# Four DMA pieces of a weight sum moved behind a row fetch, in a fused two-block forward pass

## The chip, the cores and the metric

The kernel runs on one core of a Trainium2 chip. The metric is the device time of one launch in microseconds (us), the median of several runs. Engines are named TensorE (matmul), VectorE, ScalarE, GpSimd and SyncE; GpSimd and SyncE here do little else than issue DMAs. In the profile they are PE (PEld for its weight loads), DVE, ACT, POOL and SP.

## What is computed

The reference is a first block (attention, recurrence and gating mixers over 512 tokens of width 1024) and then a second block of two layers, on 512 latent tokens and 256 context tokens. Each layer of the second block is a mixer (Fourier, differential attention, neighbourhood attention, gated MLP) and a feed-forward with a convolution over the tokens. The part around the change, cut to what matters:

```python
m_lat = split(silu(c) @ w_ada[li] + b_ada[li], 6)          # modulation, also for the context
...
x   = x   + m_lat[2] * (y  @ w_out[li])
ctx = ctx + m_ctx[2] * (yc @ w_out[li])
h  = rms_norm(x,   g_ffn[li]) * (1 + m_lat[4]) + m_lat[3]
x  = x + m_lat[5] * conv_ffn(h, ffn_up[li], ffn_conv[li], ffn_conv_b[li], ffn_down[li])
# conv_ffn: z = h @ w_up; depthwise conv of 3 taps over tokens; g, v = split(z); (silu(g) * v) @ w_down
```

## The kernel before

**Products.** Every fp32 product is made of three passes over parts rounded to a shorter format: high x high, high x low and low x high (`three_products`, L237 to L239). So each unit of weights (128 x 1024) is split on the chip: ScalarE writes the high part (`split_high`, L559), VectorE the rest (`split_low`, L567).

**Weights.** SyncE streams units into a ring of four slots (`stream_weights`), one DMA of 512 KB a unit, as `unit_used` frees a slot. In the rise (the product with `ffn_up`) of the first layer there are 44 units, 0 to 43; behind units 5 to 35 a further unit with a part of `w_ada` for the second layer is loaded, which VectorE multiplies with the rows of silu(c) (`modulate`, L582).

**Sums of weights.** The falls (products with `ffn_down`) and the second rise are done with seven products instead of eight of half the size (Strassen-Winograd), for which sums of weight blocks are needed: s1, s2, s3 and s4, made of the stored blocks a11, a12, a21 and a22. They are made by DMAs from DRAM to DRAM which GpSimd issues (`sum_blocks`): a copy, in 2 pieces for a fall, then an accumulating DMA, in 4 pieces. For a fall that is 24 pieces:

s1 <- a21, s1 += a22, s3 <- a21, s3 += a11, s2 <- s1, s2 += a11, s4 <- s2, s4 += a12.

Without `first` each piece waits until the one before it has landed. With `first` only the first piece of a group waits for that, and piece n of a group waits until `first + n + 1` units of the phase are done by TensorE, so that one piece goes with each unit; the call returns the number with which the next group goes on. SyncE waits for all 24 sums of the first fall before it loads the first unit of that fall, with the rise nearly over.

**Order of GpSimd's queue around the change.** An engine's instructions run in order. In the mixer (`mixers`, layer 0) GpSimd waits until the attention scores are made, fetches x back and issues the 24 pieces of `fall0`. Then, in `feed_forward`, it waits for the norm's first column sum (`stat`) and issues the fetch of the conditioning rows (L2796), c for the latents and for the context on all 128 partitions, 1024 KB, into the free end of `hidden`. It waits for `rows_ready`, stores the rows after SiLU to DRAM (L2808) and issues the 36 pieces of the second rise's sums (`rise`), with `first` = 3. At the end of the rise it fetches the first half of the stored rows for the fall (L2948), where VectorE uses them at L3015.

**The other engines there.** ScalarE and VectorE make the norm of x and of the context (L488 to L510). TensorE takes the products of units 0 and 1 while the norm is being made (`open_latents`, `open_context`, L670 and L673). Then ScalarE waits for the fetch and takes SiLU of the rows (L2803, `rows_ready`), and only behind it splits unit 2. VectorE waits for `rows_ready` before its first work of the rise (L2922), the convolution taps of unit 0 (L2878, L2883). Behind the first tap comes the low part of unit 2 (L567), on which TensorE's unit 2 waits. The SiLU of the gate is L2849 and the product of gate and value L2894.

```python
pool.wait_ge(start.sem, start.base + 1)
rows_in.up(pool.dma_start(rows_up[:, 0:2], c_rows), 16)
...
act.wait_ge(rows_in.sem, rows_in.n)
rows_ready.up(act.activation(rows_up[:, 0:2], rows_up[:, 0:2], ACT.Silu))
...
dve.wait_ge(rows_ready.sem, rows_ready.n)
```

Of the kernel before, what the change touches and what calls it, by code (L numbers as in the profile page):

```python
# [183 lines left out]
def start_phase(K):  # L184
    for s in K.signals.values():
        s.base = s.n
# [151 lines left out]
def block_rows(K, group, name):  # L338

    stored, sums = K.blocks[group]  # L340
    return stored[STORED.index(name)] if name in STORED else sums[SUMMED.index(name)]


def sum_blocks(K, pool, group, to, name, add, pieces, first=None):

    done, made = K.signals["unit_done"], K.signals["sums_made" if group == "rise" else "fall_sums_made"]
    count = K.blocks[group][1].shape[1]  # L350
    for n in range(pieces):
        rows = lambda x: block_rows(K, group, x)[n * count // pieces:(n + 1) * count // pieces].rearrange(
            "t (q f) c -> (t q) (f c)", f=4)
        if made.n and (n == 0 or first is None):
            pool.wait_ge(made.sem, made.n)
        if first is not None:
            pool.wait_ge(done.sem, done.base + first + n + 1)
        if add:
            made.up(pool.dma_start(rows(to), rows(name), accum_op=ALU.add, max_dma_last_dim=8192), 16)
        else:  # L360
            made.up(pool.dma_start(rows(to), rows(name)), 16)
    return n + 1 if first is None else first + pieces
# [2396 lines left out]
def entries(count, behind):  # L2759

    return [n + sum(m < n for m in behind) for n in range(count + RING + 1)]


def feed_forward(K, layer, sums, c_rows):
# [10 lines left out]
    with ExitStack() as ctx:  # L2775
# [13 lines left out]
        if c_rows is not None:  # L2789
# [3 lines left out]
            @K.block.gpsimd  # L2793
            def _(pool):
                pool.wait_ge(start.sem, start.base + 1)
                rows_in.up(pool.dma_start(rows_up[:, 0:2], c_rows), 16)  # L2796

        waits = modulated_norm(K, layer, 1, with_ctx, h, hid[:, 0:KD, :], hid[:, KD, :], sums, warm=0 if with_ctx else 2)
        if c_rows is not None:
            @K.block.scalar  # L2800
            def _(act):
                act.wait_ge(rows_in.sem, rows_in.n)
                rows_ready.up(act.activation(rows_up[:, 0:2], rows_up[:, 0:2], ACT.Silu))  # L2803

            @K.block.gpsimd
            def _(pool):
                pool.wait_ge(rows_ready.sem, rows_ready.n)
                rows_out.up(pool.dma_start(K.silu_rows, rows_up[:, 0:2]), 16)  # L2808
                n = sum_blocks(K, pool, "rise", "s1", "a21", False, 3, 3)
                n = sum_blocks(K, pool, "rise", "s3", "a21", False, 3, n)  # L2810
                n = sum_blocks(K, pool, "rise", "s1", "a22", True, 6, n)
                n = sum_blocks(K, pool, "rise", "s3", "a11", True, 6, n)
                n = sum_blocks(K, pool, "rise", "s2", "s1", False, 3, n)
                n = sum_blocks(K, pool, "rise", "s2", "a11", True, 6, n)
                n = sum_blocks(K, pool, "rise", "s4", "s2", False, 3, n)
                sum_blocks(K, pool, "rise", "s4", "a12", True, 6, n)
            K.entries, K.loop_first = entries(2 * KF, UP_MODS), 2
# [1010 lines left out]
def mixers(K, layer, ctx_out, dram, sums, plain):  # L3828
    late, tables = K.loaded_late, K.signals["loaded_tables"]
    with ExitStack() as ctx:  # L3830
# [11 lines left out]
        with ExitStack() as rope_room:  # L3842
# [12 lines left out]
            @K.block.gpsimd  # L3855
            def _(pool):
                pool.wait_ge(stat.sem, stat.n)
                tables.up(pool.dma_start(rope[:, :, :], dram["rope"]), 16)
# [64 lines left out]
        @K.block.gpsimd  # L3923
        def _(pool):
            pool.wait_ge(K.unit_done.sem, all_projected)
            late.up(pool.dma_start(dft[:, :, :], dram["dft"]), 16)
            for table, src in ((ws[:, :, :], dram["gmlp_ws"][:, layer]),
                               (bias[:, :, :, :], dram["na_bias"][:, layer])):
                tables.up(pool.dma_start(table, src), 16)
            pool.wait_ge(scored.sem, all_scored)  # L3930
            w = S + C if ctx_out else S
            K.signals["x_back"].up(pool.dma_start(K.xT[:, :, 0:w], K.x_apart[:, :, 0:w]), 16)
            group = f"fall{layer}"
            sum_blocks(K, pool, group, "s1", "a21", False, 2)
            sum_blocks(K, pool, group, "s1", "a22", True, 4)
            sum_blocks(K, pool, group, "s3", "a21", False, 2)
            sum_blocks(K, pool, group, "s3", "a11", True, 4)
            sum_blocks(K, pool, group, "s2", "s1", False, 2)
            sum_blocks(K, pool, group, "s2", "a11", True, 4)
            sum_blocks(K, pool, group, "s4", "s2", False, 2)  # L3940
            sum_blocks(K, pool, group, "s4", "a12", True, 4)
        start_phase(K)

        @K.block.vector
# [228 lines left out]
```

## Time and profile before

| | |
|---|---|
| median of 3 runs | 2046.46 us (2035.87 to 2050.81) |
| the profiled execution's own time | 2047.51 us |
| its span | 2045.7 us |
| TensorE busy | 1969.7 us (96%) |
| VectorE busy | 1388.8 us (68%) |
| ScalarE busy | 844.3 us (41%) |
| GpSimd busy | 143.4 us (7%) |
| DMA: ring loads (queue q1) | 199.78 MB, 30.3% of 16 engines' span |
| DMA: GpSimd's (queue q0) | 128.22 MB, 23.3% |

The times in all rows are from one profiled execution, in us from the start of its span. Matmuls are pipelined and their ends are modelled, so that successive ones overlap in the rows. A wait in brackets behind a row is the idle time of the engine ahead of that instruction, with what ended it. The duration of a DMA instruction on GpSimd is the time to issue it, not to move the data.

### The profile page before, as it was taken

The page shows a single profiled execution, that of the slowest core. Times are in us where ns is not written, and L with a number is a line of the kernel's source. Part 1 is how long each engine was busy: PE and PEld are TensorE (multiplying, and loading weights), DVE is VectorE, ACT ScalarE, POOL GpSimd, SP SyncE. Part 2 cuts the span into 40 slices and gives each one's busy share as a digit, 9 for nine tenths or more (in the row PEclk, how much of TensorE's full clock was granted, in tenths as well). Part 3 has the DMA queues.
Part 4 walks back from the last instruction along what each step waited for, and adds up shares of the span by engine and source line. Part 5 has one row for each costly group of instructions (what it writes and reads, how often), then busy time and mean ns, then how long its engine had stood idle before and what let it go on. Part 6 is the DMA issues. An engine that isn't in the chain of part 4 may idle for free.

```text
span 2045.7 us, 31490 instructions
## 1 busy us (share of the span) xinstructions
PE 1969.7 (96%) x12385; PEld 1667.0 (81%) x12385; DVE 1388.8 (68%) x2227; ACT 844.3 (41%) x1332; POOL 143.4 (7%) x240
## 2 busy tenths in 40 slices
PE   8999999999999899979999999999999899999999
PEld 6777776577788778768888889997788786999999
DVE  6764424656448584568887768787468657688997
ACT  5621113744346543321111124444346445566754
POOL 0001000000030010000000000000040100000000
PEclk9989999999999999989999999999999999999999
DMA  5223135522362457658898844554362767855564
GB/s 195 72 62 103 56 103 195 197 87 82 132 178 77 186 131 176 168 186 282 220 270 216 264 117 133 176 165 135 133 186 67 206 183 229 223 186 184 180 202 160
DMA packets 92255, 332.62 MB, mean 163 GB/s; under 512 B 9872, under 2 KB 10896, under 8 KB 85088
## 3 DMA queue, kind: packets, MB, share of 16 engines
q1 hardware_dynamic: 73952, 199.78, 30.3%
q0 software_dynamic: 16656, 128.22, 23.3%
q10 hardware_dynamic: 1520, 2.85, 0.4%
q8 instruction: 89, 1.46, 0.3%
q14 instruction: 38, 0.31, 0.0%
HBM read 315.60 MB, written 99.09 MB: 203 GB/s over the span
## 4 chain that ended last, share of the span: by engine, by line
PE 78%; DMA 9%; DVE 8%; ACT 4%; issue 2%; ACTq 0%; POOL 0%; DVEq 0%
PE psum L237 21%; PE psum L239 20%; PE psum L238 20%; DMA fall_sums<-in_w_fall 7%; PE psum L896 3%; PE psum L857 2%; PE psum L884 2%; DMA fall_sums<-fall_sums 1%; PE psum L670 1%; PE psum L2221 1%; PE psum L1597 1%; PE psum L2093 1%; PE psum L245 1%; PE psum L1623 1%; PE psum L1615 1%
## 5 line engine op out<-in xcount | busy, mean ns | idle before, releaser
L237 PE MATMUL psum<-h_high,unit_high 128*128 128x512 f32 (+2 forms) x1548 | 539.5, 349 | 24.8 <-DVE unit_low L567 13.7
L239 PE MATMUL psum<-h_high,unit_low 128*128 128x512 f32 (+2 forms) x1548 | 526.0, 340 | 0.0
L238 PE MATMUL psum<-h_low,unit_high 128*128 128x512 f32 (+2 forms) x1548 | 525.4, 339 | 0.0
L237 PEld LDWEIGHTS psum<-h_high,unit_high 128*128 128x128 f32 x1548 | 294.0, 190 | 62.4 <-DVE unit_low L567 13.9
L239 PEld LDWEIGHTS psum<-h_high,unit_low 128*128 128x128 f32 x1548 | 293.4, 190 | 30.4
L238 PEld LDWEIGHTS psum<-h_low,unit_high 128*128 128x128 f32 x1548 | 294.3, 190 | 28.8 <-issue 2.4
L559 ACT CAST unit_high<-ring 128x1024 fp32r<-128x1024 f32 x111 | 116.1, 1046 | 248.1 <-PE psum L239 248.1
L567 DVE TENSOR_TENSOR unit_low<-ring,unit_high 128x1024 fp32r<-128x1024 f32 x111 | 135.4, 1220 | 61.8 <-ACT unit_high L559 61.8
L969 ACT ACTIVATE probs<-psum,neg_max 128x768 f32<-128x768 f32 (+4 forms) x136 | 98.6, 728 | 127.8 <-DVE neg_max L928 115.6
L928 DVE TENSOR_REDUCE neg_max<-psum 128x1 f32<-128x768 f32 (+4 forms) x136 | 97.3, 739 | 22.9 <-PE psum L857 21.8
L2878 DVE TENSOR_SCALAR conv_out<-psum,parameters 128x512 f32<-128x512 f32 x88 | 55.5, 672 | 78.4 <-PE psum L239 63.8
L2883 DVE SCALAR_TENSOR_TENSOR conv_out<-psum,parameters,conv_out 128x511 f32<-128x511 f32 (+1 forms) x176 | 100.3, 612 | 10.2 <-DVE conv_out L2878 4.3
L896 PE MATMUL psum<-v,turned 128*128 128x64 f32 x784 | 99.6, 271 | 0.5 <-DVE v L946 0.5
L896 PEld LDWEIGHTS psum<-v,turned 128*128 128x128 f32 x784 | 96.6, 194 | 3.7 <-issue 2.2
L237 PE MATMUL psum<-y_high,unit_high 128*128 128x512 f32 (+1 forms) x256 | 94.0, 367 | 0.0
L239 PE MATMUL psum<-y_high,unit_low 128*128 128x512 f32 (+1 forms) x256 | 93.5, 365 | 0.0
L238 PE MATMUL psum<-y_low,unit_high 128*128 128x512 f32 (+1 forms) x256 | 93.2, 364 | 0.0
L237 PE MATMUL psum<-unit_high,h_high 128*128 128x512 f32 x176 | 77.2, 438 | 0.0
L3001 ACT CAST unit_high<-ring 128x1024 fp32r<-128x1024 f32 (+1 forms) x41 | 40.0, 976 | 86.7 <-PE psum L239 86.7
L3248 ACT CAST more_units_high<-ring 128x1024 fp32r<-128x1024 f32 (+1 forms) x56 | 57.3, 1024 | 33.5 <-PE psum L239 31.3
L237 PE MATMUL psum<-totals_high,more_units_high 128*128 128x256 f32 x248 | 70.3, 283 | 0.7 <-DVE xT L3310 0.7
L3248 ACT CAST unit_high<-ring 128x1024 fp32r<-128x1024 f32 (+1 forms) x55 | 56.0, 1018 | 35.8 <-PE psum L239 26.3
(512 smaller groups left out, 4096.9 us busy)
## 6 DMA issues: line engine op xcount, KB each, us to landing
ring<-in_w_units SPq DMA_DIRECT2D x237, 512.0 KB, 4.3
ring<-fall_sums SPq DMA_DIRECT2D x40, 512.0 KB, 3.7
fall_sums<-in_w_fall POOLq DMA_DIRECT2D x24, 768.0 KB, 7.0
block_sums<-in_w_blocks POOLq DMA_DIRECT2D x24, 768.0 KB, 9.0
ring<-block_sums SPq DMA_DIRECT2D x36, 512.0 KB, 3.6
ring<-in_w_fall SPq DMA_DIRECT2D x30, 512.0 KB, 3.7
ring<-in_w_blocks SPq DMA_DIRECT2D x27, 512.0 KB, 4.3
stacked_heads<-head_parts POOLq DMA_DIRECT2D x48, 192.0 KB, 4.9
```

The source lines that it names most:

```text
L237: pe.matmul(out, lh, rh, start=first, stop=False, skip_group_check=True)
L238: pe.matmul(out, lh, rl, start=False, stop=False, skip_group_check=True)
L239: return pe.matmul(out, ll, rh, start=False, stop=last, skip_group_check=True)
L559: act.copy(K.w_high[:, (K.unit + j) % 2], source).then_inc(K.high_split.sem, 1)
L567: dve.tensor_tensor(K.w_low[:, q % 2], K.ring[:, e % RING], K.w_high[:, q % 2].bitcast(F32), ALU.subtract).then_inc(K.unit_used.sem, 1)
L857: mm = pe.matmul(score_tile(t, c, c0, c0 + w), lhs, rhs, start=(g == 0), stop=(g == len(group) - 1), skip_group_check=len(group) > 1)
L896: mm = pe.matmul(K.ps[6][:, 0:HD], turned[:, t % 2, b * P:b * P + P], items[t]["v"](tile), start=(b == 0), stop=(b == len(tiles) - 1))
L928: max_ready.up(dve.reduce_max(neg_max[:, t, c:c + 1], score_tile(t, c, 0, kw), AX, negate=True))
L969: exped.up(act.activation(probs[:, t % depth, c, 0:kw], score_tile(t, c, 0, kw), ACT.Exp, bias=neg_max[:, t, c:c + 1], accum_out=row_sum[: ...
L2878: ins = dve.tensor_scalar(t(j, c0, c0 + w), bank[:, 0:w], column(wc + 44), column(bc), ALU.mult, ALU.add)
L2883: ins = dve.scalar_tensor_tensor(part, bank[:, src:src + w - 1], column(wc + 88 * (tap - 1)), part, ALU.mult, ALU.add)
L3248: act.copy(room(n)[0][:, 0:width(n)], K.ring[:, e % RING, 0:width(n)]).then_inc(K.high_split.sem, 1)
```

## The change

The four accumulating pieces of s4 += a12 of the first fall leave the mixer's queue of GpSimd and go behind the fetch of the rows and the store of their SiLU, as the first group of those that go with the units of the rise. They take the numbers 3 to 6, and the 36 pieces of `rise` go on from 7, four units later than before. The second layer keeps the old order.

```diff
--- before.py
+++ after.py
@@ -2806,7 +2806,8 @@
             def _(pool):
                 pool.wait_ge(rows_ready.sem, rows_ready.n)
                 rows_out.up(pool.dma_start(K.silu_rows, rows_up[:, 0:2]), 16)
-                n = sum_blocks(K, pool, "rise", "s1", "a21", False, 3, 3)
+                n = sum_blocks(K, pool, "fall0", "s4", "a12", True, 4, 3)
+                n = sum_blocks(K, pool, "rise", "s1", "a21", False, 3, n)
                 n = sum_blocks(K, pool, "rise", "s3", "a21", False, 3, n)
                 n = sum_blocks(K, pool, "rise", "s1", "a22", True, 6, n)
                 n = sum_blocks(K, pool, "rise", "s3", "a11", True, 6, n)
@@ -3938,7 +3939,8 @@
             sum_blocks(K, pool, group, "s2", "s1", False, 2)
             sum_blocks(K, pool, group, "s2", "a11", True, 4)
             sum_blocks(K, pool, group, "s4", "s2", False, 2)
-            sum_blocks(K, pool, group, "s4", "a12", True, 4)
+            if layer:
+                sum_blocks(K, pool, group, "s4", "a12", True, 4)
         start_phase(K)
```

## Rows read from the trace of the kernel before

**Rows 1.** The page, chain that ended last, shares of the span by line.

```profile
PE psum L237 21%; PE psum L239 20%; PE psum L238 20%; DMA fall_sums<-in_w_fall 7%; PE psum L896 3%; PE psum L857 2%; PE psum L884 2%; DMA fall_sums<-fall_sums 1%; PE psum L670 1%; PE psum L2221 1%; PE psum L1597 1%; PE psum L2093 1%; PE psum L245 1%; PE psum L1623 1%; PE psum L1615 1%
```

**Rows 2.** The same chain in order of time, 690 to 930: start, us, what.

```profile
696.60 12.44 DMA fall_sums<-in_w_fall
...
869.90 8.45 DMA hidden<-in_c_rows
878.37 1.92 ACT hidden L2803
```

**Rows 3.** Waits in 840 to 900: us in total, times, longest.

```profile
DVE conv_out L2878 <- ACT hidden L2803: 14.5, 1, 14.5
...
PE psum L237 <- DVE unit_low L567: 13.7, 1, 13.7
```

**Rows 4.** By stretches: us; busy PE, PEld, DVE, ACT, POOL; PEclk, DMA share, GB/s.

```profile
869.10:882.76 13.66, 0.00 (x0) 0.00 (x1) 2.45 (x4) 2.84 (x2) 1.92 (x3) 0.66 0.60 172
882.76:893.20 10.44, 10.44 (x49) 8.95 (x50) 7.68 (x12) 1.78 (x2) 0.00 (x0) 0.79 0.43 137
893.20:901.53 8.33, 8.33 (x51) 7.33 (x49) 4.67 (x7) 1.90 (x2) 0.00 (x0) 1.00 0.25 84
901.53:1240.00 338.47, 337.80 (x1947) 297.65 (x1946) 267.37 (x405) 65.39 (x66) 25.21 (x36) 1.00 0.79 223
```

**Rows 5.** Timeline of GpSimd, 830 to 1300.

```profile
847.92 0.82 POOL L359 DMA_DIRECT2D fall_sums<-in_w_fall  x1 [7.22 <-DMA fall_sums<-fall_sums]
...
869.38 0.80 POOL L359 DMA_DIRECT2D fall_sums<-in_w_fall  x1 [6.95 <-DMA fall_sums<-in_w_fall]
...
1193.65 0.80 POOL L359 DMA_DIRECT2D block_sums<-in_w_blocks  x1 [7.54 <-PE psum L239]
1240.98 0.58 POOL L2948 DMA_DIRECT2D conv_out<-silu_rows  x1 [46.53 <-DVE hidden L2894]
```

**Rows 6.** Timeline of TensorE, 865 to 912.

```profile
864.80 1.47 PE L670 MATMUL psum<-h_low,unit_high 128*128 128x256 f32 x8
...
868.82 0.28 PE L239 MATMUL psum<-h_high,unit_low 128*128 128x256 f32 x1
882.76 0.80 PE L237 MATMUL psum<-h_high,unit_high 128*128 128x512 f32 x1 [13.67 <-DVE unit_low L567]
...
883.78 0.63 PE L239 MATMUL psum<-h_high,unit_low 128*128 128x512 f32 x1
...
887.38 0.39 PE L239 MATMUL psum<-h_high,unit_low 128*128 128x512 f32 x1
...
893.20 0.40 PE L237 MATMUL psum<-h_high,unit_high 128*128 128x512 f32 x1
```

**Rows 7.** Timelines of ScalarE and of VectorE, 847 to 890.

```profile
847.42 0.69 ACT L488 ACTIVATE hidden<-psum,scalars 128x512 f32<-128x512 f32 x1 [0.71 <-PE psum L476]
...
863.25 1.28 ACT L2803 ACT_TABLE_LOAD   x1
...
880.31 1.26 DVE L2878 TENSOR_SCALAR conv_out<-psum,parameters 128x512 f32<-128x512 f32 x2 [14.48 <-ACT hidden L2803]
881.49 1.22 DVE L567 TENSOR_TENSOR unit_low<-ring,unit_high 128x1024 fp32r<-128x1024 f32 x1
...
889.37 1.22 DVE L567 TENSOR_TENSOR unit_low<-ring,unit_high 128x1024 fp32r<-128x1024 f32 x1
```

**Rows 8.** Landings: block_sums in 900 to 1240; fall_sums, whole span; the page's L2948.

```profile
DMA to landing us min/median/max: 6.4/8.9/10.3
...
DMA to landing us min/median/max: 2.5/5.4/15.6
...
conv_out<-silu_rows POOLq DMA_DIRECT2D x1, 512.0 KB, 4.7
```

**Rows 9.** VectorE: splits in 840 to 1300; first use of the fall's rows.

```profile
L567 DVE TENSOR_TENSOR unit_low<-ring,unit_high x45: 1212/1217/1224, 846.8 to 1238.6; 128x1024 fp32r<-128x1024 f32 x45
...
1251.95 1.22 DVE L3015 SCALAR_TENSOR_TENSOR ring<-ring,conv_out 128x1024 f32<-128x1024 f32 x1
```

## The prediction

> **What bounds the kernel now.** I read the page first: TensorE is busy 96% of the span, yet the chain that ended last gives 7% of it to the transfers of the fall's weight sums, and 1% more in the part of them that copies sums [rows 1]. A DMA chain can set the end only where TensorE runs dry behind it, so the next view was that chain in order of time. It shows a run of GpSimd transfers from 696.60 to 869.38, each released by the landing of the one before, then the fetch of the conditioning rows (8.45 us), then SiLU on ScalarE, then VectorE, then TensorE at 882.76 [rows 2]. The view of waits gives the same link from the other side: in 840 to 900 us TensorE waited once for 13.7 us, on VectorE, which had waited 14.5 us for ScalarE's SiLU [rows 3]. The table by stretches says that this is the only hole here: no matmul in 869.10 to 882.76, 10.44 us for the unit after it at a granted clock of 0.79, 8.33 us for the next at 1.00, and then TensorE busy 337.80 of 338.47 us until the rise ends [rows 4]. So the bound is TensorE everywhere around the change except in one hole of 13.66 us and a slow unit behind it.
>
> Why the hole exists: GpSimd issues in order. All 24 pieces of the first fall's sums stand ahead of the fetch, and each but the first waits for the landing before it. The fetch itself waits only for the first column sum of the norm and was free to go when that sum was ready: ScalarE, which waits for the same signal, took it at 847.42 [rows 7]. It went at 869.90 instead, behind the last four pieces (the first at 847.92, the last at 869.38) [rows 2, 5].
>
> **The change part by part.**
>
> *Removed ahead of the fetch.* Four accumulating pieces, three of 768 KB and one of 512 KB. In GpSimd's order the fetch now follows the second piece of s4 <- s2, behind which GpSimd was idle from 840.70 on (847.92 less the 7.22 us that it waited) [rows 5], and then waits for the column sum. I take 847.7 for its issue, 847.42 plus 0.3 us for the signal's way to GpSimd, an estimate (one of 6 us would do no harm). With the 8.45 us that it took beside a piece [rows 2] it lands at 856.2; with the longest landing of any transfer of the sums, 15.6 us [rows 8], it lands at 863.3.
>
> *What is late next.* ScalarE. It works on the norm and loads the SiLU table from 863.25, for 1.28 us [rows 7]. So SiLU starts at 864.53 instead of 878.37, which is 13.84 us earlier, and even the slowest fetch is in time by 1.2 us. Everything behind SiLU moves by 13.84 us if nothing else holds it:
> - VectorE's first convolution tap goes from 880.31 to 866.47; it also needs unit 0 from TensorE, which ends at 864.80 + 1.47 = 866.27 [rows 6], 0.2 us early.
> - The split of unit 2 ends at 881.49 + 1.22 - 13.84 = 868.87 [rows 7]; TensorE's last matmul of unit 1 (256 columns) starts at 868.82 and ends at 869.10 by the trace's model; the pipeline takes the next one before that end, and 0.12 us behind the start (unit 3's 48 matmuls take 8.33 us, so 512 and 256 columns average 0.17, and the shorter has a third of the pair's 0.35) it could start unit 2 at 868.94 [rows 4, 6]. The two meet within 0.1 us, so the hole closes fully: unit 2 starts at 868.94 instead of 882.76, 13.82 us earlier.
> - Unit 2 then runs right behind busy matmuls. In the trace a matmul of 512 columns takes 0.63 us behind the hole (1.2 GHz) and 0.39 us from 887 on (2.4 GHz), and the stretch has a granted clock of 0.79, the next one 1.00 [rows 4, 6]. Without the hole I take the 8.33 us of unit 3 in place of 10.44 us: 2.11 us more.
> - The split of unit 3 is the next test: it ends at 889.37 + 1.22 - 13.84 = 876.75 [rows 7], and unit 3 is wanted at 868.94 + 8.33 = 877.27. Cover 0.5 us; if VectorE's chain slips by more, TensorE waits for the excess, up to some 2 us if unit 2 gains nothing.
>
> Unit 3 starts at 877.27 instead of 893.20 [rows 6]: **15.93 us** gained.
>
> *Added in the rise.* The same four pieces, now issued when units 3 to 6 are done, and every one of the 36 pieces of the rise four units later; the last is then issued at 1193.65 + 4 x 8.33 = 1226.98 on the clock of before [rows 5]. The four cost GpSimd 0.80 us each to issue, on an engine that waits on TensorE there. For the DMA rings the stretch merely changes which piece stands beside which unit: 36 such pieces went by with landings of 6.4 to 10.3 us while TensorE kept busy as said [rows 4, 8]. The last four are issued when units 39 to 42 are done, where no modulation units are loaded any more. I cost them at nothing; bounds: 0 from that row, and 4 x 0.80 = 3.2 us if each issue held VectorE up and VectorE had no slack. Below nothing I see no way, since TensorE has nothing left to gain there.
>
> *Waits that come later.* The first fall's loads need all 24 sums. The last is now issued at the end of unit 6, three units behind 901.53 [rows 4], so at 926.5, and lands at 937 or so, while the fall begins only at the rise's end near 1240. The rise's sums are read in the second feed-forward, behind a whole fall and a whole mixer. The second layer keeps its 24 pieces ahead of its norm and fetches no rows behind them, so it moves as a whole.
>
> One rule speaks against the added part. The row first: beside 36 GpSimd issues the split of a unit on VectorE (two inputs in SBUF) took 1.212 to 1.224 us each in 45 units, those without a piece beside them among the 45 [rows 9]. The Trainium skill, page "GPSIMD Engine Reference", section "Specifications", says that GpSimd shares its way into SBUF with VectorE, with contention when the VectorE instruction has two SBUF inputs. By that rule four more issues could cost VectorE up to their own length and the sum would be 12.7 us gained in place of 15.9; the trace does not agree that such a cost is there.
>
> **The sum.** Against the profiled execution's own 2047.51 us (span 2045.7): 2047.51 - 15.93 = 2031.6 us. It lies 1.05 us above the median of the runs, 2046.46; by the median the sum is 2030.5. I take 2031.0, a gain of 0.76%.
>
> **The rivals.**
>
> 1. *The head keeps a wait.* VectorE, ScalarE or the port takes over from the fetch: the two covers above are 0.1 and 0.5 us. For it: these thin covers. Against: the same instructions ran back to back on VectorE in the trace without another wait, so their times are known. Price: the 2.11 us of the slow unit, or the 3.2 us of the issues, or both: 2033.1 to 2036.3, say 2034.
>
> 2. *More than the hole.* The three runs of before span 14.9 us, from 2035.87 to 2050.81. If that spread comes from the length of the landing chain (up to 12.44 us a piece, 172.8 us in all from 696.60 to 869.38 [rows 2, 5]), the change removes it too and the time stays near 2031. If it comes from elsewhere, it stays, and the fastest run gives 2035.87 - 15.93 = 2020; a median among such runs would be near 2024. The first is the simpler reading, since up to 15 us of a longer chain would now be hidden ahead of the fetch.
>
> 3. *Given back at the end of the rise, and slower.* The fetch of the rows for the fall stands in GpSimd's queue behind the shifted pieces. Before, it had 46.5 us free ahead of it, went at 1240.98, took 4.7 us [rows 5, 8] and was first used at 1251.95 by VectorE [rows 9], ahead of the split for the next unit, so a late one stops TensorE. If four pieces drain one behind the other from 1202 on, a landing above (1251.95 - 4.7 - 1202) / 4 = 11.3 us each begins to cost, and above 15.3 us each it costs more than the 15.93 us gained. At the longest landing in the trace, 15.6 us, the fetch lands at 1269.1, 17.1 us late: 2047.51 - 15.93 + 17.1 = 2048.7. Against: the 36 pieces there landed in 8.9 us in the middle and 10.3 at most [rows 8], and a unit beside which nothing but its own load runs has a DMA share of 0.25 [rows 4], which is what the last units of the rise would be like.
>
> 4. *It does not do what it says*: the fetch still waits, since the signal that it waits for comes late. It would have to come after 864.53 - 8.45 = 856.1 to cost anything; ScalarE saw it at 847.42 [rows 7]. Price: 2047.5 at most.
>
> **How the numbers follow.** Forecast 0.63, rival 1 0.13, rival 2 with the spread from elsewhere 0.17, rival 3 0.03, rival 4 0.04. A measurement of this kernel can tell about 1% from no change, which is 2026.0 and below here, or 2066.9 and above. The forecast and rival 1 lie within 1%, rival 2 partly beyond: rival 4 within it, rival 3 mostly: faster 0.18, same 0.80, slower 0.02. The range runs from 2021 (rival 2) to 2037 (rival 1 with both prices); it leaves out the far end of rival 2, and rivals 3 and 4. The forecast's own range is 2029 to 2034.
>
> **What would show it.** Right: the fetch issued some 22 us earlier and done before ScalarE's table load ends; SiLU directly behind the table load; no TensorE wait above 1 us between 840 and 900; unit 2 in about 8.3 us at a granted clock of 1.00; the four pieces at the ends of units 3 to 6, and an unbroken TensorE until the rise ends. Wrong: a TensorE wait of several us on the split of unit 2 or 3; a clock still low in unit 2; TensorE idle in the last four units or VectorE waiting for the rows of the fall; a span that moves by much else than 15.9 us.

## The result, and the profile after

The changed kernel took 2038.96 us in the median of 20 runs (2024.56 to 2051.18), the kernel before 2047.75 us in 20 (2035.87 to 2061.61). The ratio is 0.9954, 95% interval 0.9936 to 0.9972: 9.4 us faster, by 5.7 to 13.1. The forecast was 15.9 us and a time of 2021 to 2037, so the direction was right, the size too large, and the time lies 2 us above the range. The profiled execution of the changed kernel took 2024.56 us, 23 us less than that of before: a larger gain in this one pair of executions than in the medians. Why they differ is the subject of what follows.

The page, chain that ended last, shares of the span by engine, before and then after: the DMA entries of [rows 1] are gone, and TensorE has 85% where it had 78%.

```profile
PE 78%; DMA 9%; DVE 8%; ACT 4%; issue 2%; ACTq 0%; POOL 0%; DVEq 0%
PE 85%; DVE 8%; ACT 4%; issue 2%; ACTq 0%; DVEq 0%
```

Timeline of GpSimd in the changed kernel, to be read against [rows 5]: start, us to issue, and in brackets the idle time ahead with what ended it.

```profile
838.47 0.50 POOL L361 DMA_DIRECT2D fall_sums<-fall_sums  x1 [7.89 <-DMA fall_sums<-fall_sums]
845.08 0.56 POOL L2796 DMA_DIRECT2D hidden<-in_c_rows  x1 [6.11 <-PE psum L476]
864.19 0.54 POOL L2808 DMA_DIRECT2D silu_rows<-hidden  x1 [18.55 <-ACT hidden L2803]
883.83 0.83 POOL L359 DMA_DIRECT2D fall_sums<-in_w_fall  x1 [19.10 <-PE psum L239]
...
908.23 0.80 POOL L359 DMA_DIRECT2D fall_sums<-in_w_fall  x1 [7.42 <-PE psum L239]
916.45 0.53 POOL L361 DMA_DIRECT2D block_sums<-in_w_blocks  x1 [7.42 <-PE psum L239]
...
1203.91 0.80 POOL L359 DMA_DIRECT2D block_sums<-in_w_blocks  x1 [7.42 <-PE psum L239]
1217.78 0.58 POOL L2949 DMA_DIRECT2D conv_out<-silu_rows  x1 [13.07 <-DVE hidden L2895]
```

The fetch now waits for a matmul of the norm, not for a transfer, and goes 0.26 us behind ScalarE's read of the same sum (844.82 below). The four pieces go with units 3 to 6, and the last piece of the rise still leaves 13 us free ahead of the rows for the fall.

ScalarE and VectorE, against [rows 7]:

```profile
844.82 0.69 ACT L488 ACTIVATE hidden<-psum,scalars 128x512 f32<-128x512 f32 x1 [0.70 <-PE psum L476]
...
860.68 1.28 ACT L2803 ACT_TABLE_LOAD   x1
861.98 1.92 ACT L2803 ACTIVATE hidden<-hidden 128x2048 f32<-128x2048 f32 x1
```

```profile
863.93 1.26 DVE L2879 TENSOR_SCALAR conv_out<-psum,parameters 128x512 f32<-128x512 f32 x2 [0.68 <-ACT hidden L2803]
865.11 1.22 DVE L567 TENSOR_TENSOR unit_low<-ring,unit_high 128x1024 fp32r<-128x1024 f32 x1
```

SiLU has no bracket: it stands directly behind the table load, since the rows had long landed. TensorE (against [rows 6]) goes from unit 1 to unit 2 without a wait. Unit 2 takes 8.53 us, from 866.38 to the start of unit 3 at 874.91, and the stretches (against [rows 4]) give it a granted clock of 1.00:

```profile
866.24 0.28 PE L239 MATMUL psum<-h_high,unit_low 128*128 128x256 f32 x1
866.38 0.50 PE L237 MATMUL psum<-h_high,unit_high 128*128 128x512 f32 x1
...
874.91 0.40 PE L237 MATMUL psum<-h_high,unit_high 128*128 128x512 f32 x1
```

```profile
866.50:874.90 8.40, 8.40 (x49) 7.34 (x49) 7.56 (x12) 1.79 (x2) 0.00 (x0) 1.00 0.37 126
874.90:883.10 8.20, 8.20 (x50) 7.20 (x49) 4.68 (x7) 1.90 (x2) 0.00 (x0) 1.00 0.43 129
883.10:1217.00 333.90, 333.22 (x1948) 293.45 (x1947) 267.57 (x405) 65.64 (x66) 28.53 (x40) 1.00 0.85 235
```

In this pair of executions everything around the change happened as forecast, to within 0.3 us. What the pair could not show is whether the hole of 13.7 us is there in every execution.

### The profile page after: what moved, and what is told of

It reads as the page before. It is cut to its first block, busy times and chain, and to the rows that moved or that the text cites. A ratio compares the mean times of both kernels' runs of the same rounds, so it can differ in the third digit from the quotient of the medians.

```text
span 2022.8 us, 31491 instructions
## 1 busy us (share of the span) xinstructions
PE 1956.9 (97%) x12385; PEld 1656.3 (82%) x12385; DVE 1389.3 (69%) x2227; ACT 846.5 (42%) x1332; POOL 143.8 (7%) x240
## 4 chain that ended last, share of the span: by engine, by line
PE 85%; DVE 8%; ACT 4%; issue 2%; ACTq 0%; DVEq 0%
PE psum L237 22%; PE psum L239 22%; PE psum L238 21%; PE psum L896 3%; PE psum L884 2%; PE psum L857 2%; PE psum L670 2%; PE psum L2221 1%; PE psum L245 1%; PE psum L2093 1%; PE psum L1597 1%; PE psum L2627 1%; PE psum L673 1%; PE psum L1623 1%; DVE neg_max L928 1%
## 5 line engine op out<-in xcount | busy, mean ns | idle before, releaser
L237 PE MATMUL psum<-h_high,unit_high 128*128 128x512 f32 (+2 forms) x1548 | 533.6, 345 | 12.4 <-DVE unit_low L1470 4.8
L2884 DVE SCALAR_TENSOR_TENSOR conv_out<-psum,parameters,conv_out 128x511 f32<-128x511 f32 (+1 forms) x176 | 100.4, 612 | 10.2 <-DVE conv_out L2879 4.3
L3002 ACT CAST unit_high<-ring 128x1024 fp32r<-128x1024 f32 (+1 forms) x41 | 40.1, 978 | 86.7 <-PE psum L239 86.6
L3254 DVE TENSOR_TENSOR more_units_low<-ring,more_units_high 128x1024 fp32r<-128x1024 f32 (+1 forms) x56 | 66.6, 1194 | 9.6 <-ACT more_units_high L3249 9.4
```

Source lines behind the costliest of these rows:

```text
L237: pe.matmul(out, lh, rh, start=first, stop=False, skip_group_check=True)
L2884: ins = dve.scalar_tensor_tensor(part, bank[:, src:src + w - 1], column(wc + 88 * (tap - 1)), part, ALU.mult, ALU.add)
L3254: dve.tensor_tensor(lower, K.ring[:, (first + n) % RING, 0:width(n)], upper.bitcast(F32), ALU.subtract).then_inc(K.unit_used.sem, 1)
```

## The experiments

All ratios are to the kernel before, in the same job on the same chip. For every profiled execution I read the same things: the time from the first piece of the fall's sums (L361) to the norm's first column sum as ScalarE reads it (L488), TensorE's wait ahead of unit 2, the time from the first piece to the start of unit 3, and what lies before and behind.

**Is the hole always there, is the gain given back, do the moved pieces cost something?** Four kernels. `b1` is the kernel before, `a1` the changed one. Theories A, B and C are set out in what was expected of these two.

> The kernel before once more, unchanged, for what differs between two executions of one program. Theory A (the hole was of usual length in the profiled execution; the missing 6 us are scatter of the granted clock elsewhere): TensorE's wait ahead of unit 2 is 12 to 15 us again, and the ratio to before is 1.000 within 0.004. Theory B (the profiled execution had an unusually long chain of landings): the wait is 4 to 10 us here.

> The changed kernel once more. Theory A: no TensorE wait above 1 us around unit 2, the stretch from the norm's first column sum to the start of unit 3 is 15.9 us shorter than in b1, and what else differs between the spans lies where the granted clock differs. Theory B: the stretch is only 6 to 12 us shorter than in b1. Theory C (the gain is given back later): the stretch is 15.9 us shorter, and a later one, in the rise or behind it, is 4 to 8 us longer at the same clock. Ratio to before by all of them near 0.995.

In `act_fetch` all 24 pieces stay, and only the fetch leaves GpSimd's queue:

```diff
+                K.behind_stat(act)        # finish_norm, ScalarE, behind the first rstd
...
-                rows_in.up(pool.dma_start(rows_up[:, 0:2], c_rows), 16)
+                K.signals["rows_early"].up(act.dma_start(rows_up[:, 0:2], c_rows), 16)
```

> The fetch of the rows alone moves, to ScalarE's queue behind the first column sum; all 24 pieces stay where they were, and the rise keeps its 36 pieces at units 3 to 38. It closes the hole without the added pieces. Theories A and B: the same time as a1, ratio about 0.995. Theory C, with the moved pieces as the place where the gain is given back: 4 to 8 us faster than a1.

In `hole_kept` the pieces are moved and the hole is kept open:

```diff
                 pool.wait_ge(start.sem, start.base + 1)
+                pool.wait_ge(K.unit_done.sem, K.unit_done.base + 2)
                 rows_in.up(pool.dma_start(rows_up[:, 0:2], c_rows), 16)
```

> The changed kernel with the fetch also waiting until TensorE has done unit 1, which opens the hole again with the pieces still moved. TensorE's wait: done at about 869, fetch 5 to 8.5 us, SiLU 1.9, tap and split 2.5, so 10 to 13.5 us. Theories A and B: within 0.3% of before, and the stretch from the column sum to unit 3 as in before or some 3 us shorter. Theory C: 4 to 8 us slower than before, with the excess in the rise.

Measured: b1 1.0007 (0.9978 to 1.0037), a1 0.9951 (0.9922 to 0.9981), act_fetch 0.9946 (0.9916 to 0.9976), hole_kept 0.9994 (0.9964 to 1.0024). So the hole closed without the moved pieces gains as much as with them, and with a hole kept open they cost nothing, each to within some 6 us. act_fetch has no wait of TensorE ahead of unit 2. The profiles say more exactly what the moved pieces cost in the rise. From the start of unit 3 to the fetch of the rows for the fall it is 1223.15 - 875.37 = 347.78 us in a1, and 1240.98 - 893.20 = 347.78 us in the kernel before [rows 5, 6]. The two rows of a1:

```profile
875.37 0.40 PE L237 MATMUL psum<-h_high,unit_high 128*128 128x512 f32 x1
...
1223.15 0.58 POOL L2949 DMA_DIRECT2D conv_out<-silu_rows  x1 [13.19 <-DVE hidden L2895]
```

Theory C in the form "the rise gives it back" falls. But the profile of b1 did not show the hole of 12 to 15 us that theory A expected. Waits in 820 to 900 of b1, and below in hole_kept, where the kernel itself keeps the wait:

```profile
PE psum L237 <- DVE unit_low L567: 7.3, 1, 7.3
```

```profile
PE psum L237 <- DVE unit_low L567: 10.0, 1, 10.0
```

Theory B, a shorter chain of transfers, was wrong too: 172.0 us from first piece to fetch in b1, 173.3 in the execution of before. It was TensorE that came later, its column sum 156.3 us behind the first piece instead of 150.8. The stretches say why. First b1 around its first piece (702.0), then before around its own (696.6):

```profile
695.00:700.00 5.00, 3.73 (x17) 3.54 (x18) 2.07 (x5) 2.60 (x7) 0.00 (x0) 0.63 0.57 239
700.00:705.00 5.00, 4.31 (x21) 4.01 (x21) 1.73 (x6) 1.28 (x5) 1.04 (x2) 0.50 0.50 157
705.00:710.00 5.00, 5.00 (x12) 2.77 (x12) 1.32 (x5) 0.99 (x2) 0.00 (x0) 0.50 1.04 447
```

```profile
690.00:695.00 5.00, 3.38 (x29) 2.98 (x28) 3.02 (x7) 3.75 (x10) 0.00 (x0) 1.00 0.91 370
695.00:700.00 5.00, 4.07 (x25) 2.90 (x25) 2.78 (x10) 1.69 (x6) 1.04 (x2) 1.00 0.63 210
700.00:705.00 5.00, 4.33 (x29) 2.92 (x27) 1.79 (x5) 1.72 (x3) 0.00 (x0) 1.00 0.98 423
```

The column before the last two is the granted clock: the same part of the program ran for some 10 us at 0.50 (1.2 GHz) in b1 and at 1.00 in before. Here is the whole stretch from the first piece to the column sum, before and then b1. TensorE does the same 895 matmuls and is busy 5.57 us longer:

```profile
696.60:847.42 150.82, 142.05 (x895) 118.42 (x896) 85.62 (x194) 57.12 (x122) 13.78 (x21) 0.99 0.68 183
702.00:858.30 156.30, 147.62 (x895) 122.38 (x896) 85.73 (x193) 57.14 (x123) 14.61 (x22) 0.95 0.68 180
```

The chain of transfers was not longer at the lower clock. That gave theory D: unit 2 starts at the later of two chains, and the hole is their difference.

**Does delay on TensorE's path vanish in the hole?** `before_delay` and `after_delay` put idle matmuls ahead of the column sum:

```diff
             pe.wait_ge(K.signals["added"].sem, ready)
+            if n == 0 and K.delay:                        # 14, in this norm alone
+                keep_warm(K, pe, K.ps[5], K.delay)
```

> The kernel before with 14 idle matmuls (about 6 us) put into TensorE's queue ahead of the norm's first column sum of the first feed-forward. Theory D (the start of unit 2 is the later of two chains, GpSimd's transfers, which don't depend on TensorE's clock, and TensorE's own path, which does, so the hole was 13.7 us only where the clock was high in the mixer, and 7.3 us in b1): the 6 us vanish in the hole. The hole is 7 to 8 us with a column sum 151 + 6 us behind the first piece, or 1 to 2 us with one at 156 + 6; time within 2 us of before, if anything lower. Theory E (the hole is of fixed length behind TensorE's path, and the gain is lost elsewhere): 6 us slower than before, ratio 1.003, with the hole unchanged.

> The changed kernel with the same 14 idle matmuls. Theory D: here TensorE's path alone sets the end, so they cost their 6 us: 6 us above a1, ratio to before about 0.998, so that of the change's gain of 10 us only some 4 are left. Theory E: also 6 us above a1. The two differ by before_delay.

I had sized them wrong: each matmul appears as two of 0.43 us, so they took 12 us, not 6 (timeline of TensorE in before_delay; the view of waits below it):

```profile
844.52 12.18 PE L245 MATMUL psum<-constants 128*128 128x512 f32 x28
```

```profile
PE psum L237 <- DVE unit_low L569: 2.0, 1, 2.0
```

With 12 us theory D asks for 13.7 - 12 = 1.7 us of hole where the clock was high. 2.0 came out, with the first piece to unit 3 at 196.5 us as without the delay. In after_delay unit 3 came 192.9 us behind the first piece, 11.9 later than in after. TensorE's path then sets the end, or nearly so, in both kernels. They should take about the same time, some 2 us above before (12 less the gain of 10); both measured 1.0014 (0.9993 to 1.0036, and 0.9994 to 1.0035). A hole of fixed length would give before_delay 1.0059, outside its interval. The same 12 us cost the changed kernel all of its gain and more, and the kernel before 3 us (-1 to 7). This is the run that decides for D against E.

**How many pieces must go?** `one_moved` leaves three pieces ahead of the fetch, `two_moved` two; `sum_blocks` gets a range of pieces for it.

```diff
-            if layer:
-                sum_blocks(K, pool, group, "s4", "a12", True, 4)
+            sum_blocks(K, pool, group, "s4", "a12", True, 4, None, None if layer else range(3))   # range(2)
```

> Only the last of the four pieces is moved. The chain of transfers is one piece and one issue shorter, about 7.5 us. Theory D: with a column sum at 156 us behind the first piece the hole is closed (7.3 - 7.5) and the gain is that of the whole change; with one at 151 us 6 us of hole stay. By the timed runs a ratio of 0.996 to 0.997, near a1's. Theory E: half the hole stays in every execution.

> Two of the four pieces moved. The chain of transfers is two pieces and their issues shorter, 14.5 to 15 us, which is more than the longest hole seen (13.7). Theory D: no TensorE wait above 1 us ahead of unit 2 (at most 1 us if the transfers are slow), so two pieces give all that four do.

> Two of four pieces moved, timed. Theory D: as the whole change, ratio equal to a3's and a4's within 0.003, and no hole above 1 us unless the transfers are slow in that execution (a hole of up to 1.5 us where the column sum lies at 151 us and the chain is as long as in b3).

one_moved: 0.9982 (0.9959 to 1.0005). Its profile had the column sum at 150.9 us and a hole of 8.2, two more than expected, as its 20th piece went 145.8 us behind the first, against 143.6 in before. The interval holds D's 0.996 to 0.997 and E's value as well, so it tells nothing between them. Two pieces are nearly enough: no wait in the first profile (column sum at 156.3), 2.3 us in the second (150.8, more than the 1.5 us that I allowed), and 0.9938 (0.9911 to 0.9965) beside 0.9946 and 0.9952 of the whole change in the same job.

**How long is the hole usually?** Further profiles of both kernels, the last three with timed runs.

> The kernel before once more, for its profile alone. Theory D: the time from the first piece to SiLU is 181 us within 2 us, as in the two profiles so far (181.8 and 180.9), whichever time the column sum comes at; column sum and hole add up, so that 151 us goes with 13 to 14 us of hole and 156 us with 7 to 8. Theory E: the hole does not follow the column sum.

> The kernel before once more, for its profile. Theory D: column sum (from the first piece) and TensorE's hole add up to 164 us within 1.5 us, as in the three so far (164.5, 163.6, 164.1). If the column sum lies at 156 us or later in most of these looks, the mean gain of about 10 us is accounted for; if it lies at 151 us in most, some 4 us of the shortfall stay open.

> The kernel before, one more execution of the same kind as b3: column sum from the first piece plus hole is 164 us within 1.5 us by theory D, with a column sum at 151, 153 or 156 us.

> The changed kernel once more, for its profile. Theory D: no hole, and unit 3 starts 30.1 us behind the column sum whatever else differs, so that the time from the first piece to unit 3 is 181 us with a column sum at 151 and 186 with one at 156, against 195 to 197 us in the kernel before in either case.

> The changed kernel, timed again. If the gain is what the stages give (theory D with looks that are typical), the ratio to before is 0.993 within 0.002; if something is given back elsewhere in most executions, or the looks are not typical, it is 0.995 again. In the look: first piece to unit 3 between 180.8 and 186.2 us, no hole.

> As a3, a second set of timed runs of the changed kernel: 0.993 by the stages of the looks, 0.995 by the timed runs so far; in the look again 180.8 to 186.2 us from the first piece to unit 3, depending on where the column sum lies (151 to 156 us).

> The kernel before, timed as its own control: ratio 1.000 within 0.003. In the look: column sum and hole add up to 163.5 to 166 us, first piece to unit 3 is 195 to 199 us.

Ratios: a3 0.9946 (0.9921 to 0.9972), a4 0.9952 (0.9919 to 0.9985), b5 0.9997 (0.9965 to 1.0028). All profiled executions of the two kernels, in us (clock: the mean granted clock of the whole execution):

| execution | clock | first piece at | to column sum | hole | sum of the two | to unit 3 | unit 3 to end |
|---|---|---|---|---|---|---|---|
| before | 0.987 | 696.6 | 150.8 | 13.7 | 164.5 | 196.6 | 1152.5 |
| b1 | 0.982 | 702.0 | 156.3 | 7.3 | 163.6 | 195.4 | 1154.2 |
| b2 | 0.985 | 700.5 | 153.1 | 11.0 | 164.1 | 195.8 | 1149.2 |
| b3 | 0.990 | 692.3 | 150.9 | 15.1 | 166.0 | 198.8 | 1155.3 |
| b4 | 0.989 | 696.8 | 150.8 | 14.9 | 165.7 | 198.6 | 1148.1 |
| b5 | 0.992 | 690.9 | 150.8 | 15.4 | 166.2 | 198.9 | 1147.9 |
| after | 0.992 | 693.9 | 150.9 | 0 | | 181.0 | 1147.9 |
| a1 | 0.994 | 694.6 | 150.8 | 0 | | 180.8 | 1151.8 |
| a2 | 0.986 | 704.7 | 153.9 | 0 | | 183.9 | 1152.7 |
| a3 | 0.983 | 705.3 | 156.1 | 0 | | 186.0 | 1151.9 |
| a4 | 0.984 | 703.7 | 156.2 | 0 | | 186.2 | 1152.7 |

Before, the time to unit 3 does not follow the column sum: 195.4 to 198.9 us, with the transfers setting it. After, it does: 181 to 186 us, 30 us behind the column sum each time. My bound of 1.5 us on the sum of the two was a little narrow (b3 to b5 lie 1.7 to 2.2 us above 164), since the chain of transfers itself varies: from the first piece to the fetch it took 172.0 us in b1, 172.5 in b2, 173.3 in before and 174.5 to 174.8 in b3 to b5. So of the 8.1 us between the shortest hole and the longest, 5.5 come from TensorE's path and the rest from the transfers. Behind unit 3 the means are 1151.2 and 1151.4 us: nothing is given back there.

The column sum follows the granted clock of the stretch between the first piece and itself. In the 16 profiled executions without added matmuls, of all kernels, TensorE does 895 matmuls in it each time. At a granted clock of 0.99 or 1.00 (eight executions) the column sum lies at 150.8 to 150.9 us, at 0.97 (two) at 153.1 and 153.9, at 0.95 (six) at 156.1 to 156.3.

**What stays open.** By the profiled executions the stretch to unit 3 is 197.4 - 183.6 = 13.8 us shorter in the mean, which asked for a ratio of 0.993; a3 and a4 gave 0.9946 and 0.9952. The timed runs, 163 of the kernel before and 56 of the changed one on several chips, have means of 2049.8 and 2039.9 us: 9.9 us, give or take 2.1 (95%, from their scatter of 6.5 and 7.2 us). The whole times of the profiled executions themselves differ by only 9.6 us in the mean. Those of the changed kernel reached the first piece 4.0 us later, and ahead of it the two kernels have the same instructions, so that part is scatter. Another part may be that the profiled executions were not typical: four of the six of before had a mean granted clock of 0.987 or more, and 43 of the 143 timed runs whose clock was recorded. An estimate from the table: the stretch is 17.3 us shorter at the high clock (four executions of before, two of after) and 10.2 us at the lower one, and with 30% and 70% of the two that is 12.3 us. Whether this accounts for all of the difference was not shown, since the timed runs can't be taken apart by stages.

## Why the prediction was wrong

- **The bound, and the mechanism.** Held: the fetch was late because of its place in GpSimd's queue, and it alone held TensorE. act_fetch shows it with nothing else moved: no wait ahead of unit 2, and a ratio of 0.9946.
- **What is late next.** Held. In the execution after, SiLU followed the table load, and the step from the column sum to unit 3 was 30.1 us, as the working had it (877.27 less 847.42 is 29.9). The thin covers cost little: unit 2 took 8.53 us in after, where the units behind it took 8.21, and 8.44 in a1, where they took 8.33.
- **Unit 2 at the high clock.** Held: 8.5 us instead of 10.44.
- **The moved pieces at nothing.** Held: hole_kept 0.9994, and the rise 347.78 us long in before and in a1. VectorE's splits in the changed kernel took 1.212 to 1.226 us against the 1.212 to 1.224 of [rows 9], so the row bears out again that the issues did not hold the splits up. The Trainium skill, page "GPSIMD Engine Reference", section "Specifications", states contention between GpSimd and VectorE instructions with two SBUF inputs; it shows in none of these splits.

```profile
L567 DVE TENSOR_TENSOR unit_low<-ring,unit_high x45: 1212/1218/1226, 844.2 to 1215.4; 128x1024 fp32r<-128x1024 f32 x45
```

- **The term that was mis-sized: "15.93 us gained".** It is right for an execution like the profiled one and was taken for all. The hole is the distance between two chains, and [rows 2] and [rows 7] gave that distance for one execution, in which the clock stayed high at the start of the mixer. Over six executions it was 7.3 to 15.4 us. In their mean the whole term is 13.8 us, and by the timed runs 9.9, give or take 2.1; the difference between these two is what stays open above. With the column sum at 156 us the gain around it is 195.4 - 186.1 = 9.3 us, of which 7.3 is hole and the rest the slow unit. The timed mean lies near that end.
- **Rival 2 had the scatter on the wrong chain.** It took the 15 us between the runs of before for the length of the landing chain, which varied by 2.8 us, or for something with no part in the hole, and so put the uncertainty on the fast side. The clock scattered TensorE's path, by 5.5 us to the column sum; the hole of before swallows a part of that, and closing it lets it through. The uncertainty belonged on the slow side, and the range should have gone up to 2047.5 - 7.3 - 2 = 2038 from a hole of b1's length, and past that for the median's own scatter.
- **Rivals 1, 3 and 4** did not occur. The rows for the fall were fetched at 1217.78 and first used at 1228.76, with 6 us to spare: the transfer took 4.4 us.

## What to carry to other kernels

A wait in one profile is the difference of two chains, and what its removal gains is the mean of that difference over executions, not its value in the one that was profiled. Where one of the chains runs on TensorE's clock and the other on transfers, ask how late the first is in a run with a lower clock; each us that it is late is missing from the gain. For a fetch that stands in a queue behind long transfers, moving the fetch to another queue (act_fetch) gained the same here as moving the transfers (0.9946 and 0.9951), and two of the four pieces would have been nearly enough.

## What the runs showed of the hardware

- The granted clock of one and the same stretch differs between executions of one program: 0.50 or 1.00 around the first piece, with the column sum up to 5.5 us later where it was low. The mean clock of a run was 0.982 to 0.997 over the 20 runs of the changed kernel, and its time falls with it, by some 15 us for 0.01.
- Passes of 256 columns run at one of two paces for a whole rise, at a granted clock of 1.00 in both: a unit takes 8.33 us (8.32 in a2 and hole_kept) or 8.21 us, 5 us over the rise. The faster pace was there in 6 of the 18 profiled executions, of both kernels, and in neither of them always. The passes of 512 columns start 0.23 us apart in both. What sets the pace was not found. The groups by shape in 950 to 1150 for after (fast) and for b1:

```profile
L239 PE MATMUL psum<-h_high,unit_low 128*128 128x256 f32 x192 | 53.0, 276 | 0.0
```

```profile
L239 PE MATMUL psum<-h_high,unit_low 128*128 128x256 f32 x192 | 53.6, 279 | 0.0
```
